# A modulation chunk of layer 1 multiplied between the layers, normalised rows kept by token halves, and an early place for an expert chunk

## The chip, the core and the metric

The kernel runs on one core of a Trainium2 chip. TensorE (PE in the rows) multiplies, VectorE (DVE), ScalarE (ACT) and GpSimd (POOL) do the rest, and SyncE (SP) issues nearly all loads from HBM to SBUF in program order; 16 DMA engines carry them. The metric is the time of one execution in microseconds, lower is better.

## What is computed

Two layers over 256 latent tokens and 256 context tokens of width 1024, in float32. Each layer, cut to what matters here:

```python
mod = silu(c) @ w_ada[l] + b_ada[l]            # six vectors of 1024: sh1 sc1 gt1 sh2 sc2 gt2
h  = modulate(rms_norm(x, g_mix[l]), sh1, sc1)     # hc: the same for the context, with c_ctx
a_b, a_c, a_x, na_q, na_k, na_v, sw_q, sw_k, sw_v, ga, gb, gc = split_in(h @ w_in[l])
o_a = a_b * short_conv(a_c * a_x, conv_w[l])
o_b = neighbourhood_attention(...)             # latent queries, local latent keys and all context keys
o_c = window_attention(...)
x = x + gt1 * merge_branches((o_a, o_b, o_c), (ga, gb, gc), w_branch[l], w_out[l])
x = x + gt2 * expert_choice_ffn(modulate(rms_norm(x, g_ffn[l]), sh2, sc2), ...)   # 16 experts
```

In layer 0 the context rows go through all of it; in layer 1 (the last) they are needed only for keys and values.

## The kernel before, in words

`make_plan` writes the program as a list of steps for each layer, and every engine walks through that list and does its part of each step. Semaphores order the engines; `blk_ready` counts the PSUM tiles that TensorE has finished, `split_lo` the weight blocks that have been split.

**Dense products.** Weights come by DMA into a ring. A block of 128 output channels is split into two float32r parts (ScalarE casts, L1373; VectorE subtracts, L1614), and each product is three matmuls, L2053 to L2055: high by high, high by low, low by high. Splits run two blocks ahead.

**Modulation.** The 6144 columns of w_ada of a layer are twelve chunks of 512. A chunk is two loads of 1 MB, multiplied by `modulation` (L1952; four products for each load, in four column groups), copied by VectorE (L1617), turned by four transposes (L2005) and added into the table MOD. Chunks 4 and 5 are gt1. In layer 1, chunks 4 to 9 are multiplied during the window attention and just after it, and chunks 10 and 11 in the routing step, which is also where the router's scores are formed (`window_load`, `window_ada`, kind "route").

**Between the layers.** The last expert's rows are added to X (L1874), ScalarE squares X, and the rows are normalised (XN). Then for each of eight slices of channels four transposes (L2020), the modulation by ScalarE (L1400) and the split into HH and HL by VectorE (L1641, L1642) make the moving operand of the dense products. The slices are the steps "trmod"; five go ahead, the others between the first products.

**SBUF places.** The ring has eight slots of 2 MB (128 partitions of 16 KB). In layer 1 slots 0 to 2 carry the streamed dense weights, a place after the other, and the load that doesn't fit before the end of slot 2 goes to the start (`Plan.load`). Slots 6 and 7 hold HH and HL while the layer needs them. Experts use eleven places: the eight slots, 8 (the split buffers), 9 (two halves in X and MRG, named spare) and 10 (turned_rows and a piece of CONST).

**Expert chunks.** Each expert has six chunks of 2 MB (gate, up, down, two halves each), 96 for a layer, in a fixed order. Chunk c goes to place `ORDER[l][c % NSL[l]]`, so the list ORDER gives both the places and the order of the first eleven loads. A chunk is loaded when its place is free:

```python
for c in range(len(early), NSL[l]):
    j = ORDER[l][c]
    if j < STREAM[l]:
        expert_load(*[o for a, b, o in P.occupants if a < SLOT * (j + 1) and SLOT * j < b and o.expert is None])
    else:
        expert_load(Step(used_tile=out_done))
```

The first chunks (`early`) are loaded ahead: one between the layers, two near the end of the attention, three when the last branch product is done (`dense_done`). For the slots 0 to 2 the condition is that whatever dense weights lie in that slot have been split (`split_lo`) or multiplied (`blk_ready`). From chunk 11 on a load waits for the use of the chunk that had its place (kind "moe"). `wait_released` (L1139 to L1149) writes these waits into SP's program, and since SP works in order, a load whose wait is not met holds all loads behind it.

**Order of SP's loads.** It follows the plan: a load stands where the plan makes it, and the ring place decides what it waits for.

Of the kernel before, what the change touches and what calls it, by code (L numbers as in the profile page):

```python
# [23 lines left out]
SEQ = 256  # L24
CTX = 256
TOK = SEQ + CTX
# [27 lines left out]
COL = dict(ab=0, ac=512, ax=1024, nq=1536, nk=2048, nv=2560, sq=3072, sk=3584, sv=3712, gate=3840)  # L54
SH1, SC1, GT1, SH2, SC2, GT2V = range(6)


# [38 lines left out]
class Step:  # L96

    def __init__(self, ac_tile=None, act=None, after_expert=None, arrive=None, arrived=None, at=None, b=None, bank=None, before=None, bias=None, buffer=None, casts=None,  # L100
                 bias_before=None, blk=None, br=None, c_tile=None, chunk=None, code=None, col=None, d=None, d_tile=None,
# [6 lines left out]
        self.ac_tile = ac_tile  # L108
        self.act = act
        self.after_expert = after_expert  # L110
        self.arrive = arrive
# [168 lines left out]
def ksteps(P, b):  # L280
    return [("k", b, k) for k in range(b.kk)]
# [6 lines left out]
def make_plan():  # L288
# [68 lines left out]
    def ada(l, c, loaded=None, buffer=0):  # L357
# [14 lines left out]
        return go  # L372

    def window_load(l, c):

        return l, c, [P.load([(0, (4, 512), ("w_ada", l, 512 * c, 512, 4 * r, 4))]) for r in range(2)]
# [12 lines left out]
    for l in range(DEPTH):  # L389
# [29 lines left out]

        turns = turn_steps(0, KD if l else KD // 2)  # L420

        def col_chunk(name, l=l):
            return [P.load([(0, (8, 256), ("w_in", l, COL[name] + 256 * r, 256))]) for r in range(2)]
        ac_tiles = []
        for name in ("ac", "ax", "ab"):
            ch = first_ac if l == 0 and name == "ac" else col_chunk(name)
# [288 lines left out]
        if last:  # L715
            for _ in range(3):
                expert_load(dense_done)
# [121 lines left out]
def hybrid_dit_kernel(nc, A, out):  # L839
# [7 lines left out]
    with ctx:  # L847
# [698 lines left out]
        def _(dve):  # L1546
# [53 lines left out]
            for l in range(DEPTH + 1):  # L1600
                for s in P.steps[l]:
# [13 lines left out]
                    elif kind == "ada":  # L1615
                        dve.wait_ge(blk_ready, s.tile.ready)
                        nc.vector.tensor_copy(MB[s.buffer][:], BLK[s.tile.bank][:]).then_inc(dve_evicted, 1)  # L1617
                    elif kind == "ada2":
                        if s.v == GT2V:
# [19 lines left out]
                    elif kind == "trmod":  # L1639
                        dve.wait_ge(act_evicted, s.tile.act)  # L1640
                        link(nc.vector.tensor_copy(HH[:, s.k, :], FT[s.k % 2][:]))  # L1641
                        nc.vector.tensor_tensor(HL[:, s.k, :], FT[s.k % 2][:], HH[:, s.k, :].bitcast(f32), ALU.subtract).then_inc(ht_ready, 1)  # L1642
                    elif kind == "done":
# [290 lines left out]
        def _(pe):  # L1934
# [23 lines left out]
            for l in range(DEPTH):  # L1958
                first_block = True
                for s in P.steps[l]:  # L1960
# [10 lines left out]
                    elif kind == "ada":  # L1971
                        modulation(s)
                    elif kind == "xt":
                        pe.wait_ge(dve_evicted, s.blk.out_tile.dve)
# [47 lines left out]
                    elif kind == "k" and s.blk.out == "nv":  # L2022
# [7 lines left out]
                        hi, lo = HH[:, kd, 128 * tt:128 * tt + 128], HL[:, kd, 128 * tt:128 * tt + 128]  # L2030
                        wh, wl = natural(WH[b.buffer][:])[:, j, :], natural(WL[b.buffer][:])[:, j, :]
# [6 lines left out]
                    elif kind == "k":  # L2038
# [11 lines left out]
                        hi, lo = {"h": (HH, HL), "m": (MH[l], ML[l]), "o0": (OH[l][0], OL[l][0]), "o1": (OH[l][1], OL[l][1]),  # L2050
                                  "o2": (OH[l][0], OL[l][0])}[b.src]
                        t, wh, wl = BLK[b.tile.bank][:, 0:b.n], WH[b.buffer][:, k, :], WL[b.buffer][:, k, :]
                        mm(t, wh, hi[:, k, 0:b.n], start=k == 0, stop=False)  # L2053
                        mm(t, wh, lo[:, k, 0:b.n], start=False, stop=False)  # L2054
                        last = mm(t, wl, hi[:, k, 0:b.n], start=False, stop=k == b.kk - 1)  # L2055
                        if k == b.kk - 1:
# [268 lines left out]
```

## Time and profile before

| | |
|---|---|
| median of 3 runs | 1836.38 us (1835.15 to 1837.97) |
| profiled execution, its own time | 1836.14 us |
| span in its profile | 1834.3 us |
| mean granted TensorE clock | 0.976 |
| TensorE busy | 1686.4 us, 92% |
| VectorE, ScalarE, GpSimd busy | 42%, 26%, 6% |
| DMA | 543.83 MB, mean 296 GB/s |

Busy time is an average over stages with different limits: the two attention parts and the two expert parts alternate, and each has to be read on its own. The slices of the page show which is which: where DMA moves some 426 GB/s the experts are being streamed. Layer 1 begins near 1031 us, its window attention ends near 1300, its routing is at 1374 to 1390, and its experts run from 1390 to the end.

### The profile page before, as it was taken

What the parts mean: (1) busy time and instruction counts of PE and PEld (TensorE: products, weight loads), DVE (VectorE), ACT (ScalarE), POOL (GpSimd) and SP (SyncE); (2) the same over time, 40 slices, a digit from 0 to 9 for tenths busy, and PEclk for the clock granted to TensorE, in tenths of its full rate; (3) what the DMA queues carried; (4) which work ended last, traced back from release to release, by engine and by line L of the source; (5) the groups of instructions that cost most, each with busy time, mean ns of one, the idle gap of its engine ahead of it and who ended that gap; (6) DMA issues with size and microseconds to landing.
All of it is one profiled execution on the core that took longest, in us unless ns stands there. A gap on an engine that the chain in (4) does not pass through costs nothing.

```text
span 1834.3 us, 26452 instructions
## 1 busy us (share of the span) xinstructions
PE 1686.4 (92%) x10822; PEld 974.9 (53%) x10822; DVE 765.9 (42%) x1742; ACT 476.6 (26%) x1048; POOL 109.5 (6%) x149
## 2 busy tenths in 40 slices
PE   5999999999998999999998799999999998787876
PEld 3887777776664333333232498877882332222222
DVE  3455566665424233332323665577753222111111
ACT  4224455552133100000000535555441000000001
POOL 1101210000001000000000012200000000000000
PEclk9999999999998999999999999999999999999988
DMA  9533231127778999999999774247899999999997
GB/s 351 159 92 95 84 92 58 37 79 262 268 274 350 409 428 427 428 428 427 428 427 427 275 226 132 76 132 261 284 366 381 426 426 426 427 424 426 426 426 288
DMA packets 149987, 543.83 MB, mean 296 GB/s; under 512 B 10026, under 2 KB 88304, under 8 KB 124652
## 3 DMA queue, kind: packets, MB, share of 16 engines
q1 hardware_dynamic: 147056, 535.35, 74.5%
q0 software_dynamic: 2400, 6.16, 1.3%
q8 instruction: 87, 1.43, 0.3%
q10 hardware_dynamic: 412, 0.64, 0.1%
q14 instruction: 32, 0.26, 0.0%
HBM read 539.13 MB, written 2.98 MB: 296 GB/s over the span
## 4 chain that ended last, share of the span: by engine, by line
PE 67%; DMA 25%; DVE 3%; ACT 2%; SPq 1%; issue 1%; POOL 0%; DVEq 0%; ACTq 0%
PE bank L2193 19%; PE bank L2053 11%; PE bank L2054 10%; PE bank L2055 10%; DMA ring<-in_w_exp_gate 8%; DMA ring<-in_w_exp_down 8%; DMA ring<-in_w_exp_up 5%; DMA spare<-in_w_exp_gate 3%; PE bank L1952 2%; PE bank L2082 2%; PE bank L2106 2%; PE bank L2167 2%; PE bank L2092 2%; PE bank L2222 1%; DMA ring<-in_w_in 1%
## 5 line engine op out<-in xcount | busy, mean ns | idle before, releaser
L2193 PE MATMUL bank<-ring,XEP 128*32 128x256 f32 (+1 forms) x2384 | 385.3, 618 | 32.0 <-DMA ring<-in_w_exp_gate 15.5
L2053 PE MATMUL bank<-HH,WH 128*128 128x512 f32 (+1 forms) x800 | 286.4, 358 | 4.8 <-DVE HL L1642 4.0
L2054 PE MATMUL bank<-HL,WH 128*128 128x512 f32 (+1 forms) x800 | 275.4, 344 | 0.0
L2055 PE MATMUL bank<-HH,WL 128*128 128x512 f32 (+1 forms) x800 | 274.9, 344 | 0.0
L2193 PEld LDWEIGHTS bank<-ring,XEP 128*32 128x32 f32 (+1 forms) x2384 | 114.7, 130 | 272.3 <-issue 226.4
L1614 DVE TENSOR_TENSOR WL<-ring,WH 128x1024 fp32r<-128x1024 f32 (+1 forms) x172 | 184.6, 1076 | 139.9 <-ACT WH L1373 139.1
L1874 DVE TENSOR_TENSOR X<-X,bank 128x512 f32<-128x512 f32 x184 | 113.9, 681 | 185.9 <-PE bank L2222 100.2
L1373 ACT CAST WH<-ring 128x1024 fp32r<-128x1024 f32 (+1 forms) x172 | 158.0, 926 | 126.4 <-PE bank L2055 64.7
L2193 PE MATMUL bank<-ring,HIDT 128*32 128x256 f32 (+1 forms) x1232 | 153.0, 479 | 31.1 <-DMA ring<-in_w_exp_down 31.1
L2053 PEld LDWEIGHTS bank<-HH,WH 128*128 128x128 f32 x800 | 151.7, 190 | 50.0 <-issue 26.7
L2055 PEld LDWEIGHTS bank<-HH,WL 128*128 128x128 f32 x800 | 151.8, 190 | 18.5
L2054 PEld LDWEIGHTS bank<-HL,WH 128*128 128x128 f32 x800 | 152.1, 190 | 16.0
L2193 PEld LDWEIGHTS bank<-ring,HIDT 128*32 128x32 f32 (+1 forms) x1232 | 56.1, 123 | 110.4 <-issue 73.7
L1521 ACT ACTIVATE HIDT<-bank 128x512 f32<-128x512 f32 (+1 forms) x32 | 15.7, 490 | 373.4 <-PE bank L2255 373.4
L1909 DVE TENSOR_TENSOR HID<-TH,bank 128x512 f32<-128x512 f32 (+1 forms) x32 | 17.7, 554 | 212.9 <-issue 204.7
L1860 DVE TENSOR_TENSOR YE<-bank,GT 128x512 f32<-128x512 f32 (+1 forms) x32 | 17.8, 558 | 208.5 <-PE bank L2193 208.5
L1515 ACT ACTIVATE TH<-bank 128x512 f32<-128x512 f32 (+1 forms) x32 | 15.7, 490 | 282.3 <-PE bank L2193 282.3
L2053 PE MATMUL bank<-OH,WH 128*128 128x512 f32 (+1 forms) x192 | 67.7, 353 | 1.6 <-issue 0.8
L1295 POOL TENSOR_TENSOR XEP<-XEP,MOD 128x512 f32<-128x512 f32 (+1 forms) x32 | 25.8, 828 | 666.1 <-DVE XEP L1852 666.1
L2054 PE MATMUL bank<-OL,WH 128*128 128x512 f32 (+1 forms) x192 | 64.8, 338 | 0.0
L2055 PE MATMUL bank<-OH,WL 128*128 128x512 f32 (+1 forms) x192 | 64.7, 337 | 0.0
L1267 POOL DMA_DIRECT2D BIAS<-rpb_tiled x64 | 39.3, 619 | 353.6 <-DVE SM L1752 216.6
(251 smaller groups left out, 2050.8 us busy)
## 6 DMA issues: line engine op xcount, KB each, us to landing
ring<-in_w_exp_gate SPq DMA_DIRECT2D x55, 2048.0 KB, 31.0
ring<-in_w_exp_up SPq DMA_DIRECT2D x49, 2048.0 KB, 34.7
ring<-in_w_exp_down SPq DMA_DIRECT2D x48, 2048.0 KB, 36.3
ring<-in_w_ada SPq DMA_DIRECT2D x48, 1024.0 KB, 7.6
ring<-in_w_in SPq DMA_DIRECT2D x40, 1024.0 KB, 8.3
split_slot<-in_w_exp_up SPq DMA_DIRECT2D x8, 2048.0 KB, 29.1
split_slot<-in_w_exp_down SPq DMA_DIRECT2D x8, 2048.0 KB, 33.3
ring<-in_w_in SPq DMA_DIRECT2D x28, 512.0 KB, 5.2
```

Of the source, the lines that this page charges most:

```text
L1267: pool.dma_start(BIAS[x.at][64 * rr:64 * rr + 64, :].rearrange("p (r k) -> p r k", r=4), toeplitz).then_inc(bias_in[x.bias % 2], 16)
L1373: nc.scalar.copy(natural(WH[b.buffer][:]) if b.out == "nv" else WH[b.buffer][:, 0:b.kk, :], w).then_inc(split_hi, 1)
L1614: nc.vector.tensor_tensor(wl, w, wh.bitcast(f32), ALU.subtract).then_inc(split_lo, 1)
L1874: nc.vector.tensor_tensor(xs, xs, ys, ALU.add).then_inc(x_added, 1)
L1952: last = mm(t[32 * j:32 * j + 32, :], CS[:, 4 * kk + j, :], w[:, j, :], start=kk == 0, stop=kk == 1, tile_position=(0, 32 * j))
L2053: mm(t, wh, hi[:, k, 0:b.n], start=k == 0, stop=False)
L2054: mm(t, wh, lo[:, k, 0:b.n], start=False, stop=False)
L2055: last = mm(t, wl, hi[:, k, 0:b.n], start=False, stop=k == b.kk - 1)
L2082: last = mm(SB_[x.u % 2][:, 0:x.nk], QS[x.p % 2][rows, qp, q0:q0 + 128], k, start=i == 0, stop=i == 2, tile_position=(64 * x.hh, 0))
L2092: last = nc.tensor.transpose(TB[x.u % 2][:, 128 * c:128 * c + 128], PB[x.u % 2][:, 128 * c:128 * c + 128], IDENT)
L2106: last = mm(PVB[64 * hh:64 * hh + 64, 0:SEQ], v, buf[:, hh, c, :], start=c == 0, stop=c == n - 1, tile_position=(0, 64 * hh))
L2193: last = mm(out_bank[tw * g:tw * g + tw, 0:nw], stationary(k), w[:, g::G] if spread else w[:, nw * g:nw * g + nw], start=k == 0, stop=k == ...
```

## The change

Chunk 4 of layer 1's w_ada is loaded between the two ac loads and multiplied in two halves, one before and one after the first five "trmod" steps; its copy and transposes follow the first two ac blocks. The window attention then has one chunk for each of its four head pairs (5, 6, 7, 8). HH and HL become views of one tensor HT whose outer index is the half of the tokens, so slot 7 holds only context rows, and the three dense readers and the writer are adapted. In ORDER place 7 moves up to second; chunk 1 is loaded there during the attention, and only two loads are left at `dense_done`.

```diff
-ORDER = [[2, 3, 6, 7, 4, 5, 8, 0, 1], [9, 4, 10, 3, 6, 7, 0, 5, 8, 1, 2]]
+ORDER = [[2, 3, 6, 7, 4, 5, 8, 0, 1], [9, 7, 4, 10, 3, 6, 0, 5, 8, 1, 2]]
...
+    def boundary_ada(l, c, pieces):
+        mm = P.tile(dve=True, bank=3)
+        for ch in pieces:
+            ch.used_tile = mm.ready
+        return Step(kind="ada", layer=l, l=l, v=c // 2, half=c % 2, chunk=pieces, tile=mm, buffer=0)
...
         def col_chunk(name, l=l):
-            return [P.load([(0, (8, 256), ("w_in", l, COL[name] + 256 * r, 256))]) for r in range(2)]
+            between = []
+            if last and name == "ac":
+                between = [(0, (4, 512), ("w_ada", l, 512 * GT1_0, 512, 4 * r, 4)) for r in range(2)]
+            first, second = [(0, (8, 256), ("w_in", l, COL[name] + 256 * r, 256)) for r in range(2)]
+            loaded = [P.load([part]) for part in [first] + between + [second]]
+            return loaded[:1] + loaded[-1:], loaded[1:-1]
...
+            first_ac, pieces = col_chunk("ac")
+            turns = turn_steps(0, 5)
+            boundary = boundary_ada(l, GT1_0, pieces)
+            turns += turn_steps(5, KD)
...
                 elif turns:
+                    P.add("ada_part", ada=boundary, halves=(0,))
                     P.steps[l] += turns[:5]
+                    P.add("ada_part", ada=boundary, halves=(1,))
...
                     run([("done", head), ("done", b)])
+                    P.add("ada_out", ada=boundary)
+                    turn_ada(boundary)
...
             sums = dpair(0, p)
+            if last and p == KB - 1:
+                expert_load(Step(used_tile=P.tiles))
             attention("na", p, info, atoms + sums)
...
-                now = ((4,), (5, 6), (7,), (8,))[p]
-                sums = sums[:mid] + [("call", ada(l, now[0]))] + sums[mid:] + [("call", ada(l, c)) for c in now[1:]]
+                sums = sums[:mid] + [("call", ada(l, GT1_0 + 1 + p))] + sums[mid:]
...
         if last:
-            for _ in range(3):
+            for _ in range(2):
                 expert_load(dense_done)
...
-        HH = sb("HH", [128, KD, TOK], R_HT, f32r)
-        HL = sb("HL", [128, KD, TOK], R_HT + 16384, f32r)
+        HT = sb("HT", [128, 2, 2, KD, SEQ], R_HT, f32r)
+        HH, HL = HT[:, :, 0, :, :], HT[:, :, 1, :, :]
...
+                        ft = FT[s.k % 2][:].rearrange("p (s t) -> p s t", s=2)
+                        link(nc.vector.tensor_copy(HH[:, :, s.k, :], ft))
+                        nc.vector.tensor_tensor(HL[:, :, s.k, :], ft, HH[:, :, s.k, :].bitcast(f32), ALU.subtract).then_inc(ht_ready, 1)
...
+                    elif kind == "ada_part":
+                        if 0 in s.halves:
+                            pe.wait_ge(x_added, ADD0[l] - ADDS[l - 1] + 4)
+                        modulation(s.ada, s.halves)
...
+                        if b.src == "h":
+                            t = t.rearrange("p (s t) -> p s t", t=SEQ)
+                            hi, lo = (part[:, 0:b.n // SEQ, k, :] for part in (HH, HL))
```

What the change does to the order of instructions is seen at three places.

SP at the end of layer 1's dense part, with the semaphores each load waits for (WRN is the router's weight, in_w_exp the expert chunks, split_slot place 8). Before:

```order
L1208 DMA WRN<-in_w_router 128x8x16 [waits blk_ready]
L1179 DMA ring<-in_w_exp_up 128x4096 [waits blk_ready]
L1179 DMA ring<-in_w_exp_gate 128x4096 [waits blk_ready] x2
L1188 DMA ring<-in_w_ada 128x4x512 [waits split_lo,blk_ready,chunk_used] x4
L1179 DMA ring<-in_w_exp_up 128x4096 [waits split_lo]
L1179 DMA ring<-in_w_exp_up 128x4096 [waits blk_ready]
L1179 DMA split_slot<-in_w_exp_down 128x4096 [waits blk_ready]
L1179 DMA ring<-in_w_exp_down 128x4096 [waits blk_ready,split_lo]
L1179 DMA ring<-in_w_exp_gate 128x4096 [waits blk_ready,split_lo]
```

And in the changed kernel:

```order
L1242 DMA WRN<-in_w_router 128x8x16 [waits blk_ready]
L1213 DMA ring<-in_w_exp_gate 128x4096 [waits blk_ready] x2
L1222 DMA ring<-in_w_ada 128x4x512 [waits blk_ready,split_lo,chunk_used] x2
L1222 DMA ring<-in_w_ada 128x4x512 [waits blk_ready,split_lo] x2
L1213 DMA ring<-in_w_exp_up 128x4096 [waits blk_ready,split_lo]
L1213 DMA ring<-in_w_exp_up 128x4096 [waits blk_ready]
L1213 DMA split_slot<-in_w_exp_down 128x4096 [waits blk_ready]
L1213 DMA ring<-in_w_exp_down 128x4096 [waits split_lo,blk_ready]
L1213 DMA ring<-in_w_exp_gate 128x4096 [waits blk_ready]
```

One load fewer stands ahead of w_ada, and the first expert load after w_ada, that of slot 0, waits for split_lo alone before and for blk_ready too now.

TensorE between the layers (YE and STB are the last expert's rows, CS the conditioning, XN the normalised rows). Before:

```order
L2193 MATMUL bank<-ring,HIDT_142 64x512 x8
L2222 MATMUL bank<-YE,STB_146 128x512 x8
L2020 MATMUL bank<-CONST,XN 128x128 x20
L2053 MATMUL bank<-HH,WH_80 128x256
L2054 MATMUL bank<-HL,WH_80 128x256
```

And in the changed kernel:

```order
L2239 MATMUL bank<-ring,HIDT_141 64x512 x8
L2268 MATMUL bank<-YE,STB_145 128x512 x8
L1990 MATMUL bank<-ring,CS 32x512 x4
L2062 MATMUL bank<-CONST,XN 128x128 x20
L1990 MATMUL bank<-ring,CS 32x512 x4
L2099 MATMUL bank<-HT,WH_79 128x256
L2100 MATMUL bank<-HT,WH_79 128x256
```

Four products with CS now stand on either side of the first twenty transposes.

TensorE in the window attention, first head pair (PB are the probabilities). Before:

```order
L2055 MATMUL bank<-OH_60,WL_84 128x256
L1952 MATMUL bank<-ring,CS 32x512 x8
L2092 MATMUL bank<-CONST,PB_90 128x128 x4
L2092 MATMUL bank<-CONST,PB_91 128x128 x4
L2082 MATMUL bank<-dup,QS_66 128x512 x6
```

And in the changed kernel:

```order
L2101 MATMUL bank<-OH_60,WL_83 128x256
L2138 MATMUL bank<-CONST,PB_89 128x128 x4
L2138 MATMUL bank<-CONST,PB_90 128x128 x4
L2128 MATMUL bank<-dup,QS_66 128x512 x6
```

The eight products are gone from there, one group fewer in this attention.

## Rows read from the trace of the kernel before

**Rows 1.** The page: span, and GB/s in 40 equal slices.

```profile
span 1834.3 us, 26452 instructions
...
GB/s 351 159 92 95 84 92 58 37 79 262 268 274 350 409 428 427 428 428 427 428 427 427 275 226 132 76 132 261 284 366 381 426 426 426 427 424 426 426 426 288
```

**Rows 2.** Windows: stretch, length, busy us by engine (instructions), granted clock, DMA share, GB/s.

```profile
1412.00:1810.00 398.00, 332.34 (x3185) 122.09 (x3177) 69.60 (x150) 19.84 (x49) 7.13 (x12) 0.94 1.01 426
...
1680.00:1695.00 15.00, 9.51 (x104) 3.66 (x100) 0.84 (x2) 0.76 (x2) 0.00 (x0) 0.91 1.02 430
```

**Rows 3.** Waits of TensorE, 1410 to 1815 us: in total, times, longest.

```profile
PE bank L2193 <- DMA ring<-in_w_exp_down: 23.1, 14, 2.7
```

**Rows 4.** Timeline of SP before layer 1's experts: start, length, what, count.

```profile
1339.70 0.91 SPq L1179 DMA_DIRECT2D ring<-in_w_exp_gate  x2
1341.16 15.61 SPq L1188 DMA_DIRECT2D ring<-in_w_ada  x4
1359.93 10.02 SPq L1179 DMA_DIRECT2D ring<-in_w_exp_up  x2
...
1380.31 0.33 SPq L1179 DMA_DIRECT2D ring<-in_w_exp_down  x1
1382.90 0.33 SPq L1179 DMA_DIRECT2D ring<-in_w_exp_gate  x1
1392.32 2.14 SPq L1179 DMA_DIRECT2D spare<-in_w_exp_gate  x2
```

**Rows 5.** Timeline of VectorE: the last split of the layer's dense weights.

```profile
1358.62 1.22 DVE L1614 TENSOR_TENSOR WL<-ring,WH 128x1024 fp32r<-128x1024 f32 x1 [2.35 <-ACT WH L1373]
```

**Rows 6.** Timeline of TensorE in the routing step: w_ada chunks 10 and 11.

```profile
1375.09 1.94 PE L1952 MATMUL bank<-ring,CS 128*32 128x512 f32 x8
...
1378.20 4.52 PE L1952 MATMUL bank<-ring,CS 128*32 128x512 f32 x24
```

**Rows 7.** Windows around the first loads of the experts, and at the end.

```profile
1338.70:1357.50 18.80, 17.27 (x136) 15.92 (x134) 10.07 (x14) 8.21 (x14) 2.49 (x4) 1.00 1.02 402
...
1382.90:1815.00 432.10, 362.39 (x3426) 132.94 (x3429) 78.53 (x174) 24.87 (x59) 9.51 (x16) 0.95 1.00 421
1815.00:1823.00 8.00, 5.49 (x76) 1.90 (x76) 0.42 (x1) 0.00 (x0) 0.00 (x0) 0.94 0.36 144
...
1392.00:1394.00 2.00, 2.00 (x24) 0.71 (x20) 0.00 (x0) 0.00 (x0) 0.00 (x0) 1.00 0.47 90
```

**Rows 8.** The page's DMA issues: count, size of each, us to landing.

```profile
ring<-in_w_exp_gate SPq DMA_DIRECT2D x55, 2048.0 KB, 31.0
```

**Rows 9.** Timeline of TensorE, window attention: chunk 4 (sixteen records for eight products).

```profile
1229.47 1.92 PE L1952 MATMUL bank<-ring,CS 128*32 128x512 f32 x16
```

**Rows 10.** Timeline of TensorE between the layers: last scatter, first transposes.

```profile
1029.84 2.00 PE L2222 MATMUL bank<-YE,STB 32*128 32x512 f32 x16 [0.80 <-DVE YE L1860]
1040.07 4.21 PE L2020 MATMUL bank<-CONST,XN 128*128 128x128 f32 x20 [8.24 <-ACT XN L1336]
```

**Rows 11.** VectorE's lines 1641 and 1642: ns min/median/max, first and last start.

```profile
L1641 DVE CAST HH<-FT x16: 418/426/429, 27.1 to 1050.2; 128x512 fp32r<-128x512 f32 x16
...
L1642 DVE TENSOR_TENSOR HL<-FT,HH x16: 691/692/694, 27.6 to 1050.7; 128x512 fp32r<-128x512 f32 x16
```

**Rows 12.** Window between the layers.

```profile
1037.00:1043.50 6.50, 3.43 (x16) 3.46 (x17) 5.03 (x14) 4.75 (x11) 0.00 (x0) 0.50 0.58 193
```

**Rows 13.** Timelines of SP, TensorE and VectorE around the last neighbourhood head pair.

```profile
1154.26 9.91 SPq L1188 DMA_DIRECT2D ring<-in_w_in  x2
...
1181.01 0.96 PE L2082 MATMUL bank<-KS,QS 64*128 64x512 f32 x6
...
1213.32 1.23 DVE L1614 TENSOR_TENSOR WL<-ring,WH 128x1024 fp32r<-128x1024 f32 x1
```

**Rows 14.** Timelines of VectorE and ScalarE near the end of the branch products.

```profile
1323.06 1.22 DVE L1614 TENSOR_TENSOR WL<-ring,WH 128x1024 fp32r<-128x1024 f32 x1
...
1334.40 1.05 ACT L1373 CAST WH<-ring 128x1024 fp32r<-128x1024 f32 x1 [0.60 <-PE bank L2055]
```

More of the change, by code:

```diff
@@ L55 @@
 SH1, SC1, GT1, SH2, SC2, GT2V = range(6)
+GT1_0 = 2 * GT1
 def last_in_slot(l, i):
@@ L96, with __init__ @@
 class Step:
-    def __init__(self, ac_tile=None, act=None, after_expert=None, arrive=None, arrived=None, at=None, b=None, bank=None, before=None, bias=None, buffer=None, casts=None,
+    def __init__(self, ac_tile=None, act=None, ada=None, halves=None, after_expert=None, arrive=None, arrived=None, at=None, b=None, bank=None, before=None, bias=None, buffer=None, casts=None,
                  bias_before=None, blk=None, br=None, c_tile=None, chunk=None, code=None, col=None, d=None, d_tile=None,
@@ L109, in __init__ @@
         self.act = act
+        self.ada = ada
+        self.halves = halves
         self.after_expert = after_expert
@@ L372, in ada, with turn_ada, turn @@
         return go
+    def boundary_ada(l, c, pieces):
[3 more added lines that the diff above has]
+        return Step(kind="ada", layer=l, l=l, v=c // 2, half=c % 2, chunk=pieces, tile=mm, buffer=0)
+    def turn_ada(s):
+        def turn():
+            s.out = [P.tile(dve=True)]
+            P.mods += 1
+            P.add("ada2", l=s.l, v=s.v, half=s.half, out=s.out, tile=s.tile, buffer=s.buffer)
+        P.deferred.append(turn)
     def window_load(l, c):
@@ L418, in turn_steps @@
             return [Step(kind="trmod", layer=l, which=0, k=k, ntt=4, tile=P.tile(act=True), mods=P.mods, hts=8 * l + k) for k in range(first, end)]
-        turns = turn_steps(0, KD if l else KD // 2)
         def col_chunk(name, l=l):
-            return [P.load([(0, (8, 256), ("w_in", l, COL[name] + 256 * r, 256))]) for r in range(2)]
+            between = []
[4 more added lines that the diff above has]
+            return loaded[:1] + loaded[-1:], loaded[1:-1]
+        boundary = None
+        if l == 0:
+            turns = turn_steps(0, KD // 2)
+        else:
+            first_ac, pieces = col_chunk("ac")
+            turns = turn_steps(0, 5)
+            boundary = boundary_ada(l, GT1_0, pieces)
+            turns += turn_steps(5, KD)
         ac_tiles = []
         for name in ("ac", "ax", "ab"):
-            ch = first_ac if l == 0 and name == "ac" else col_chunk(name)
+            ch = first_ac if name == "ac" else col_chunk(name)[0]
             for i in range(KB):
@@ L1617, in _ @@
                         nc.vector.tensor_copy(MB[s.buffer][:], BLK[s.tile.bank][:]).then_inc(dve_evicted, 1)
+                    elif kind == "ada_out":
+                        dve.wait_ge(blk_ready, s.ada.tile.ready)
+                        nc.vector.tensor_copy(MB[s.ada.buffer][:], BLK[s.ada.tile.bank][:]).then_inc(dve_evicted, 1)
                     elif kind == "ada2":
@@ L1640, in _ @@
                         dve.wait_ge(act_evicted, s.tile.act)
-                        link(nc.vector.tensor_copy(HH[:, s.k, :], FT[s.k % 2][:]))
-                        nc.vector.tensor_tensor(HL[:, s.k, :], FT[s.k % 2][:], HH[:, s.k, :].bitcast(f32), ALU.subtract).then_inc(ht_ready, 1)
+                        ft = FT[s.k % 2][:].rearrange("p (s t) -> p s t", s=2)
+                        link(nc.vector.tensor_copy(HH[:, :, s.k, :], ft))
+                        nc.vector.tensor_tensor(HL[:, :, s.k, :], ft, HH[:, :, s.k, :].bitcast(f32), ALU.subtract).then_inc(ht_ready, 1)
                     elif kind == "done":
@@ L2029, in _ @@
                                 pe.wait_ge(act_evicted, b.ac_tile.act)
-                        hi, lo = HH[:, kd, 128 * tt:128 * tt + 128], HL[:, kd, 128 * tt:128 * tt + 128]
+                        hi, lo = HH[:, tt // 2, kd, 128 * (tt % 2):128 * (tt % 2) + 128], HL[:, tt // 2, kd, 128 * (tt % 2):128 * (tt % 2) + 128]
                         wh, wl = natural(WH[b.buffer][:])[:, j, :], natural(WL[b.buffer][:])[:, j, :]
@@ L2049, in _ @@
                             first_block = k < KD - 1 or b.i == 0
-                        hi, lo = {"h": (HH, HL), "m": (MH[l], ML[l]), "o0": (OH[l][0], OL[l][0]), "o1": (OH[l][1], OL[l][1]),
-                                  "o2": (OH[l][0], OL[l][0])}[b.src]
                         t, wh, wl = BLK[b.tile.bank][:, 0:b.n], WH[b.buffer][:, k, :], WL[b.buffer][:, k, :]
-                        mm(t, wh, hi[:, k, 0:b.n], start=k == 0, stop=False)
-                        mm(t, wh, lo[:, k, 0:b.n], start=False, stop=False)
-                        last = mm(t, wl, hi[:, k, 0:b.n], start=False, stop=k == b.kk - 1)
+                        if b.src == "h":
+                            t = t.rearrange("p (s t) -> p s t", t=SEQ)
+                            hi, lo = (part[:, 0:b.n // SEQ, k, :] for part in (HH, HL))
+                        else:
+                            hi, lo = (part[:, k, 0:b.n] for part in {"m": (MH[l], ML[l]), "o0": (OH[l][0], OL[l][0]), "o1": (OH[l][1], OL[l][1]),
+                                                                    "o2": (OH[l][0], OL[l][0])}[b.src])
+                        mm(t, wh, hi, start=k == 0, stop=False)
+                        mm(t, wh, lo, start=False, stop=False)
+                        last = mm(t, wl, hi, start=False, stop=k == b.kk - 1)
                         if k == b.kk - 1:
```

## The prediction

> **What bounds the kernel now.** The page comes first [rows 1]: from about 1420 us almost to the end the 16 DMA engines move some 426 GB/s in every slice. The stretches of the last expert layer say whether that is the bound: from 1412 to 1810 us the mean is 426 GB/s, while in a late piece TensorE works 9.51 us of 15 [rows 2]. The waits of TensorE in that part agree: the longest in total is for expert weights still in flight [rows 3]. So from the moment the expert loads run without a gap, the end is set by how many bytes are left, and a load that starts late is paid in full.
>
> Next I read SP's own timeline in front of that stage [rows 4], because SP issues the loads in program order and a wait holds all behind it. The loads of slots 3, 6 and 7 come first (the last two from 1339.70), then the four of w_ada chunks 10 and 11 from 1341.16 to 1357, slots 0 and 5 from 1359.93, slot 8 behind them, slot 1 at 1380.31, slot 2 at 1382.90. Slot 0 was held by a weight split alone, which ends at 1359.84 [rows 5]. Slots 1 and 2 held the w_ada chunks, and go out just as TensorE's products with them end, the last at 1382.72 [rows 6]. Call that moment T0; slot 2's issue shows it, 1382.90. Until then DMA was kept busy by the other slots: 402 GB/s from 1338.7 to 1357.5 [rows 7].
>
> **The change, part by part.**
>
> *Ring places, and so slot 0.* The two additional loads between the layers and the dropped pair later shift every place in the three-slot ring. Reading the plan's load rules for the changed kernel, w_ada chunk 10 lands in slot 2 and chunk 11 in slot 0. In the order list slot 0 still stands ahead of slots 5, 8, 1 and 2. The order of SP shows it: the slot 0 load now waits for blk_ready as well, and four loads that could go stand behind it. In the changed kernel chunks 6 to 10 of the experts therefore start only at T0. What is issued before is two slots (4.2 MB), w_ada (4.2 MB) and the remainder of w_out, about 9 MB, at 402 GB/s some 22 us after 1338.7: DMA runs dry near 1360 and stands still for some 23 us.
>
> The price goes by bytes left at T0. Before: 421 GB/s for 432.1 us is 181.9 MB, and 144 GB/s for 8 us 1.2 MB more [rows 7], together 183.1 MB. After: chunks 0 to 5 have landed, 90 of 96 are left, each 2048 KB (2.097 MB) [rows 8], 188.7 MB, and the 0.5 MB of g_final: 189.3 MB. With the slow last 1.2 MB as before, 188.1 MB at 426 GB/s take 441.5 us in place of 432.1: **+9.4 us**. This already credits two things: the chunk that now comes in the attention stage (one of the six landed), and the gaps of before just after T0, where DMA stood for want of a free slot (90 GB/s at 1392 to 1394 [rows 7]); with five empty slots at T0 there are none. The rate is the uncertain part: one per cent is 4.4 us, and I allow half of that, 2 us, each way. An empty queue also has to start. The nearest row is the load issued at 1392.32, after which DMA carried only 90 GB/s until 1394: between 0 and 1.7 us, taken as **+1.0**.
>
> *Chunk 4 out of the window attention.* Its products took 1.92 us on TensorE [rows 9], where TensorE had next to no idle time, so they come off the path to T0: **-1.9** (ends -1.0, if another engine is late next, and -2.5). Its four transposes move with it, cost the same at the new place, and count as nothing. Chunks 5 and 6, once together, are spread; their number is unchanged.
>
> *Chunk 4 between the layers.* The first half, four products, goes into TensorE's wait for the normalised rows, from 1031.84 to 1040.07 [rows 10]: free, and if that cover were gone it would cost 1 us. The second half stands after five groups of transposes, ahead of the first products. Half of 1.92 us at the upper clock level is 0.96 us; at the lower level the row of eight gives 1.94 [rows 6]. Behind it waits the ramp, which is paced by VectorE: eight casts and subtractions of 426 and 692 ns are 9 us [rows 11], and TensorE has about 1 us of slack against them. The granted clock there was 0.50, the 1.2 GHz level, from 1037.0 to 1043.5 [rows 12], after TensorE had done nothing since 1031.84. If the first half kept it at 2.4 GHz, the transposes would finish earlier and the ramp start some 0.6 us sooner; if it does not, up to 1.0 us is lost. I take **-0.3**. By the Trainium skill (TensorE: Matmul & The Clock Gate, What's actually happening) the slow clock is the default and activity releases it; by that rule the sum would be 0.3 us lower, and no row here shows the clock behind such a piece of work in that wait.
>
> *Two megabytes more at the boundary.* They are queued in SP ahead of the second ac load. DMA was busy only 0.58 of 1037 to 1043.5 [rows 12], which covers them. The ab loads now wait for ring space until the ada products end, still ahead of the wait for ht_ready that already stands in SP's queue. Nothing.
>
> *Slot 7's early load in SP's queue.* It waits for the product ahead of the last neighbourhood scores, which begin at 1181.01; before, the next loads went out from 1154.26, and the first is split at 1213.32 [rows 13]. Some 4 MB in 32 us: covered. If that cover went, every microsecond would count. The first w_out load now waits for the split that ends at 1324.28, and its cast is at 1334.40 [rows 14]; 2.1 MB take about 5 us, so it too is covered.
>
> *Rows by token halves.* Products of layer 0 read 512 columns as two runs, and VectorE writes two runs. The ends are nothing, and, if the casts fell from 426 ns to the 692 of the subtraction [rows 11], 8 x 0.27 = 2.1 us in each layer's ramp. I take nothing, since each run is still 256 contiguous words.
>
> **Sum.** +9.4 + 1.0 - 1.9 - 0.3 = **+8.2 us**. The profiled execution took 1836.14 us, so it would be 1844.3; the median of the three runs is 0.24 above that execution, and I forecast **1844.5 us**, 0.4% slower. With the ends: rate 2 us each way, start -1.0 to +0.7, attention +0.9 to -0.6, ramp +1.3 to -0.3, rows up to +4.2. Not all at once, that gives 1841 to 1850.
>
> **The rivals.**
>
> *The early chunk pays in full: faster.* Place: SP's load of slot 0. If it went out before DMA ran dry (1360 is the point that decides), loading would be unbroken from 1339 to the end with one chunk less in it: 2.097 MB at 426 GB/s is 4.9 us, with the 2.2 us of TensorE 7.1, so 1829. For it: the saturated tail [rows 2]. Against: the new wait in SP's order, and the 90 GB/s at 1392 [rows 7], which show that the slots were full at the first release even before. The Trainium skill's rule is on this side (DMA: Bandwidth & Descriptors, Rules for kernel authors: issue a DMA early, wait for it late). By it the sum would be 1829; the rows say that the load behind it is later by more than it is early. Chance 0.06.
>
> *TensorE's lead hides the late loads: no change.* Chunk 6 is not wanted until six chunks are done, and TensorE could work from what has landed. If the end were TensorE's, only the 2.2 us count: 1834. For it: TensorE is busy 332 of 398 us [rows 2], so it is not far behind. Against: it waits for weights all along the tail [rows 3] and DMA has no gap in which to catch up. A load of slot 0 that was not held, but found the slots full at the first release, gives about the same 1834. Chance 0.07.
>
> *More than that: above 1850,* if the two-run rows cost what the far end says and the ramp loses as well. Chance 0.04.
>
> **How the numbers follow.** The forecast has 0.83; its own range 1841 to 1850 holds nearly all of that, which makes 8 in 10, and so it is the range. A measurement of this kernel tells about 0.2%, 3.7 us, from no change: faster 0.06, same 0.07, slower 0.87 (the forecast and the last rival).
>
> **What would show it.** In SP's timeline the first up load after the w_ada ones at about 1381, together with the end of the last ada product, and the next four right behind it; a hole of some 20 us in DMA before that, where there was none; 426 GB/s from then on without the dip at 1392. One ada group of sixteen products fewer in the window attention, and two halves around the transposes between the layers. The forecast is wrong if slot 0's load goes out near 1360, if DMA keeps moving through 1365 to 1380, or if the tail shows TensorE without waits for weights.

## The result, and the profile after

The changed kernel takes 1846.07 us (median of 4 runs, 1844.01 to 1847.17) against 1835.81 us (4 runs) before: a ratio of 1.0056 with a 95% interval of 1.0043 to 1.0069, so 8 to 13 us slower. The profiled execution has a span of 1845.3 us, 11.0 more than before. The page answers to [rows 1]:

```profile
span 1845.3 us, 26445 instructions
...
GB/s 352 156 91 95 83 92 58 59 74 275 264 276 342 410 428 427 427 427 428 428 427 425 305 190 131 66 234 200 291 199 425 427 425 426 425 426 426 425 427 296
```

One slice is 46.1 us. The row of before reads 284 366 381 426 in the slices 29 to 32; now it reads 291 199 425 427: in slice 30, ahead of the last expert layer, DMA carries little more than half of what it did, and after it the rate is 426 at once. SP's timeline there (start, length, what, count) answers to [rows 4]:

```profile
1338.87 11.27 SPq L1222 DMA_DIRECT2D ring<-in_w_ada  x4
1381.79 0.81 SPq L1213 DMA_DIRECT2D ring<-in_w_exp_up  x2
1382.65 0.43 SPq L1213 DMA_DIRECT2D split_slot<-in_w_exp_down  x1
1383.19 0.47 SPq L1213 DMA_DIRECT2D ring<-in_w_exp_down  x1
1383.83 0.36 SPq L1213 DMA_DIRECT2D ring<-in_w_exp_gate  x1
```

Between the w_ada loads and 1381.79 SP issues nothing; then five expert loads leave within 2.4 us. The first of them is that of slot 0, and TensorE's timeline of the routing step shows what released it:

```profile
1376.73 4.87 PE L1990 MATMUL bank<-ring,CS 128*32 128x512 f32 x24
1381.53 1.98 PE L2163 MATMUL bank<-MBW,CONST 128*128 128x512 f32 x4
```

The last product with w_ada ends at 1381.60, where before it ended at 1382.72 [rows 6]. The load that it frees leaves at 1381.79; this moment is called the release below (1382.90 before). The windows of the same stretch (length, busy us of PE, PEld, DVE, ACT and POOL with counts, granted clock, DMA share, GB/s) answer to [rows 7] and [rows 2]:

```profile
1358.00:1360.00 2.00, 2.00 (x19) 2.00 (x19) 0.80 (x2) 0.00 (x0) 0.00 (x0) 1.00 1.03 380
1360.00:1362.00 2.00, 1.66 (x14) 1.42 (x14) 0.00 (x0) 1.71 (x3) 0.00 (x0) 1.00 0.20 75
1360.00:1380.00 20.00, 16.36 (x118) 10.75 (x121) 9.38 (x33) 9.87 (x24) 2.84 (x1) 0.85 0.02 9
...
1381.79:1384.00 2.21, 1.95 (x6) 0.60 (x5) 0.93 (x4) 0.47 (x1) 0.00 (x0) 1.00 0.67 133
...
1384.00:1386.00 2.00, 1.43 (x8) 0.57 (x8) 1.95 (x6) 0.00 (x0) 0.00 (x0) 1.00 0.95 401
...
1392.00:1394.00 2.00, 2.00 (x24) 0.60 (x16) 0.00 (x0) 0.00 (x0) 0.00 (x0) 1.00 0.94 401
...
1381.79:1826.00 444.21, 361.51 (x3418) 132.25 (x3417) 78.25 (x174) 24.42 (x58) 9.51 (x16) 0.94 1.01 424
1410.00:1820.00 410.00, 331.33 (x3164) 121.23 (x3160) 69.68 (x150) 19.84 (x49) 7.13 (x12) 0.94 1.01 426
1820.00:1826.00 6.00, 5.17 (x80) 2.53 (x72) 0.42 (x1) 1.80 (x3) 0.00 (x0) 1.00 1.02 407
```

DMA runs at its rate until 1360, all but stops there (9 GB/s to 1380), and starts at 1381.79. From there the loading phase lasts 444.2 us, up to 1826, where it lasted 432.1, up to 1815; the release is 1.1 us earlier. These two ends lie as far apart as the ends of the spans, so 12.1 less 1.1 gives 11.0 by the choice of the ends; a firmer mark, the last products that wait for weights, follows behind the experiments. The tail is as it was: 426 GB/s, and TensorE waits for weights in flight, 26.7 us for the largest group (1410 to 1826) against 23.1 (1410 to 1815) [rows 3].

```profile
PE bank L2239 <- DMA ring<-in_w_exp_down: 26.7, 16, 2.5
```

### The profile page after: what moved, and what is told of

Its sections match the earlier page's. It is cut to its first block, busy times and chain, and to the rows that moved or that the text cites. A ratio compares the mean times of both kernels' runs of the same rounds, so it can differ in the third digit from the quotient of the medians.

```text
span 1845.3 us, 26445 instructions
## 1 busy us (share of the span) xinstructions
PE 1687.4 (91%) x10822; PEld 975.1 (53%) x10822; DVE 765.1 (41%) x1742; ACT 476.6 (26%) x1048; POOL 109.2 (6%) x149
## 4 chain that ended last, share of the span: by engine, by line
PE 70%; DMA 24%; DVE 3%; ACT 2%; SPq 1%; issue 1%; POOL 0%; DVEq 0%; ACTq 0%
PE bank L2239 20%; PE bank L2099 11%; PE bank L2100 10%; PE bank L2101 10%; DMA ring<-in_w_exp_gate 10%; DMA ring<-in_w_exp_down 6%; DMA spare<-in_w_exp_gate 2%; DMA spare<-in_w_exp_up 2%; PE bank L1990 2%; DMA ring<-in_w_exp_up 2%; PE bank L2213 2%; PE bank L2128 2%; PE bank L2152 2%; PE bank L2138 2%; PE bank L2268 1%; DMA ring<-in_w_in 1%
## 5 line engine op out<-in xcount | busy, mean ns | idle before, releaser
L2099 PE MATMUL bank<-HT,WH 128*128 128x512 f32 (+1 forms) x800 | 285.7, 357 | 2.6 <-DVE HT L1680 2.2
L2100 PE MATMUL bank<-HT,WH 128*128 128x512 f32 (+1 forms) x800 | 275.2, 344 | 0.0
L2101 PE MATMUL bank<-HT,WL 128*128 128x512 f32 (+1 forms) x800 | 274.7, 343 | 0.0
L2099 PEld LDWEIGHTS bank<-HT,WH 128*128 128x128 f32 x800 | 151.5, 189 | 48.6 <-issue 26.9
L2101 PEld LDWEIGHTS bank<-HT,WL 128*128 128x128 f32 x800 | 151.7, 190 | 18.5
L2100 PEld LDWEIGHTS bank<-HT,WH 128*128 128x128 f32 x800 | 151.8, 190 | 15.9
```

Of the source, the lines that this page charges most:

```text
L2099: mm(t, wh, hi, start=k == 0, stop=False)
L2100: mm(t, wh, lo, start=False, stop=False)
L2101: last = mm(t, wl, hi, start=False, stop=k == b.kk - 1)
```

## The experiments

The theory (A): a held load stands in SP's queue ahead of loads that could go; DMA runs dry behind it; and each chunk that is not in at the release is paid in a stage that has no DMA time to spare. The rivals: the time is lost elsewhere (B), the early chunk is worth its bytes (C), rows in two runs cost time (D). All were timed in five rounds (5 to 11 runs each), e1 to e4 and e5 to e8 each beside 21 runs of the kernel before.

| | median, us | before, us | ratio (95%) |
|---|---|---|---|
| e1 held load last | 1834.11 | 1835.93 | 0.9990 (0.9981 to 0.9998) |
| e2 hold alone | 1847.99 | 1835.93 | 1.0066 (1.0053 to 1.0079) |
| e3 early chunk alone | 1835.38 | 1835.93 | 1.0000 (0.9991 to 1.0008) |
| e4 ada alone | 1844.57 | 1835.93 | 1.0049 (1.0035 to 1.0062) |
| e5 both halves first | 1843.85 | 1835.09 | 1.0048 (1.0035 to 1.0060) |
| e6 one load ahead | 1841.43 | 1835.09 | 1.0032 (1.0020 to 1.0045) |
| e7 = e1 and e5 | 1833.08 | 1835.09 | 0.9987 (0.9978 to 0.9996) |
| e8 slot 1 first | 1832.08 | 1835.09 | 0.9981 (0.9972 to 0.9990) |

**e1: undo the hold, keep the rest of the change.** On the changed kernel:

```diff
-ORDER = [[2, 3, 6, 7, 4, 5, 8, 0, 1], [9, 7, 4, 10, 3, 6, 0, 5, 8, 1, 2]]
+ORDER = [[2, 3, 6, 7, 4, 5, 8, 0, 1], [9, 7, 4, 10, 3, 6, 5, 8, 1, 2, 0]]
```

> The changed kernel with the last five places of layer 1's order list as 5, 8, 1, 2, 0, so that no load that could go stands behind the one that is held. Theory A, the held load of slot 0 costs the time: slots 5 and 8 are issued near 1369.6 as before and slot 1 right behind, two chunks (2.15 x 4.92 us) are in before the release near 1382 and DMA is already running (1.6 us), so 12 us of the changed kernel's 1846 go: 1834 (1832 to 1837). Rival B, the time is lost elsewhere (the ramp between the layers, the rows in two runs, the later expert stage itself): 1845 to 1847. Rival C, the early chunk pays its bytes as well once the hold is gone: 1829.

Measured 1834.11. SP's timeline, and two windows:

```profile
1366.79 0.34 SPq L1213 DMA_DIRECT2D ring<-in_w_exp_up  x1
1367.18 0.42 SPq L1213 DMA_DIRECT2D split_slot<-in_w_exp_up  x1
1367.71 10.11 SPq L1213 DMA_DIRECT2D ring<-in_w_exp_down  x2
1380.21 0.33 SPq L1213 DMA_DIRECT2D ring<-in_w_exp_gate  x1
```

```profile
1360.00:1370.00 10.00, 8.90 (x74) 8.26 (x72) 2.86 (x8) 4.89 (x14) 0.00 (x0) 1.00 0.25 76
1370.00:1382.00 12.00, 10.29 (x53) 2.74 (x52) 8.90 (x32) 4.88 (x9) 2.84 (x1) 0.72 1.00 427
```

Slots 5, 8 and 1 go from 1366.79, and DMA is at 427 GB/s from 1370 on. Twelve microseconds come back by the order of five loads, with the layout, the early chunk and the ada products all in place: B falls, and so does C.

**e2: the hold alone, on the kernel before.**

```diff
-ORDER = [[2, 3, 6, 7, 4, 5, 8, 0, 1], [9, 4, 10, 3, 6, 7, 0, 5, 8, 1, 2]]
+ORDER = [[2, 3, 6, 7, 4, 5, 8, 0, 1], [9, 4, 10, 3, 6, 7, 2, 0, 5, 8, 1]]
```

> The kernel before with one edit: place 2 moved ahead of 0, 5, 8 and 1 in layer 1's order list, so that a load held by the last w_ada product stands ahead of four that could go; no ada product, chunk or layout is changed. Theory A: six chunks landed at the release near 1382.9, as in the changed kernel, and DMA stands from about 1365: 12.1 us more than before, 1848 (1846 to 1850). Rival B, the hold is harmless: 1836.

Measured 1847.99. DMA runs dry later than in the changed kernel, since three expert loads stand ahead of w_ada here, as before, in place of two. Then it stands until the release and starts as in the changed kernel (windows), and the first loads behind w_ada leave at the release (SP's timeline):

```profile
1360.00:1370.00 10.00, 9.26 (x77) 8.78 (x75) 2.11 (x5) 5.66 (x16) 0.00 (x0) 1.00 0.71 261
1370.00:1382.00 12.00, 9.62 (x59) 3.59 (x62) 8.22 (x30) 4.57 (x10) 2.84 (x1) 0.72 0.00 0
...
1382.93:1385.00 2.07, 1.95 (x6) 0.61 (x5) 1.08 (x3) 0.48 (x1) 0.00 (x0) 1.00 0.61 142
1382.93:1826.00 443.07, 364.08 (x3406) 131.97 (x3405) 78.48 (x174) 23.21 (x57) 9.50 (x16) 0.93 1.01 424
```

```profile
1382.93 0.82 SPq L1179 DMA_DIRECT2D ring<-in_w_exp_up  x2
```

So the hold, with nothing else of the change, costs 12 us, and the loading phase behind it has the same 424 GB/s. From 1360 to 1370 DMA still carried 261 GB/s here and 17 in the changed kernel, and yet this run is not the cheaper one: the price goes by the chunks that are in at the release, six in both, and not by how long DMA stands.

**e3: layout and early chunk, no ada products moved.** Of the changed kernel the loads and steps of `boundary_ada` are left out, and the window attention has its four groups of chunks again:

```diff
-            if last and name == "ac":
+            if False:
...
-            boundary = boundary_ada(l, GT1_0, pieces)
...
-                    P.add("ada_part", ada=boundary, halves=(0,))
...
-                    P.add("ada_part", ada=boundary, halves=(1,))
...
-                    P.add("ada_out", ada=boundary)
-                    turn_ada(boundary)
...
-                sums = sums[:mid] + [("call", ada(l, GT1_0 + 1 + p))] + sums[mid:]
+                now = ((4,), (5, 6), (7,), (8,))[p]
+                sums = sums[:mid] + [("call", ada(l, now[0]))] + sums[mid:] + [("call", ada(l, c)) for c in now[1:]]
```

> The layout by token halves and the early load of slot 7 alone; the ada products stay in the window attention, so ring places and the hold are as before. Theory A, the number of slots and not the bytes limits what is in when the experts begin: 1834 to 1836.5, no more than 2 us of the chunk's 4.9 come back. Rival C, the early chunk pays its bytes: 1831. Rival D, rows in two runs cost time in both ramps: 1838 to 1840.

Measured 1835.38, no change. The windows show where the 4.9 us of the chunk went:

```profile
1360.00:1370.00 10.00, 9.26 (x77) 8.78 (x76) 1.87 (x5) 5.95 (x16) 0.00 (x0) 1.00 0.66 263
...
1390.00:1392.00 2.00, 2.00 (x24) 0.66 (x20) 0.09 (x1) 0.00 (x0) 0.01 (x1) 1.00 0.53 221
```

DMA now pauses ahead of 1370, waiting for slots 5 and 8 (263 GB/s over ten microseconds, 3.8 us lost at 426), and again when all slots are full, before the first release. The number of places limits what can be in when the experts begin, not the bytes. D falls by the time, and by the cast of the changed kernel, which takes what it took before [rows 11]:

```profile
L1679 DVE CAST HT<-FT x16: 419/426/429, 27.1 to 1051.6; 128x512 fp32r<-128x512 f32 x16
```

**e4: layout and ada products, no early chunk.**

```diff
-ORDER = [[2, 3, 6, 7, 4, 5, 8, 0, 1], [9, 7, 4, 10, 3, 6, 0, 5, 8, 1, 2]]
+ORDER = [[2, 3, 6, 7, 4, 5, 8, 0, 1], [9, 4, 10, 3, 6, 7, 0, 5, 8, 1, 2]]
...
-            if last and p == KB - 1:
-                expert_load(Step(used_tile=P.tiles))
...
-            for _ in range(2):
+            for _ in range(3):
                 expert_load(dense_done)
```

> The layout and the ada products between the layers alone; slot 7 is loaded after the branch products as before (three loads there), so chunks 0 to 5 are still the ones in front of the held load. Theory A: the early load only lengthens the standstill of DMA, so the time is that of the changed kernel, 1846 (1844.5 to 1847.5). Rival C, the early chunk is worth its 2.097 MB even behind the hold: 1851.

Measured 1844.57, at the near end of A and 6 us from C. DMA carried 219 GB/s from 1360 to 1370, so it stood for a shorter time than in the changed kernel (17 GB/s), and that brought no more than these times can tell. Whether the chunk comes early or not, six are in at the release.

**e5: the second half of the ada products ahead of the transposes too.**

```diff
+            boundary = boundary_ada(l, GT1_0, pieces)
             turns = turn_steps(0, 5)
-            boundary = boundary_ada(l, GT1_0, pieces)
...
-                    P.add("ada_part", ada=boundary, halves=(0,))
+                    P.add("ada_part", ada=boundary, halves=(0, 1))
                     P.steps[l] += turns[:5]
-                    P.add("ada_part", ada=boundary, halves=(1,))
```

> The changed kernel with both halves of the ada chunk between the layers ahead of the five groups of transposes (its tile is numbered first, nothing else). In the changed kernel the second half took 1.71 us at 1045.13, right ahead of the first products, at the lower clock level. Theory A, that half is the cost between the layers: the first product with the normalised rows starts 1.5 to 2 us earlier against the first transposes, but the ramp behind it is paced by VectorE, so 0.3 to 1.0 us arrive at the release near 1381.8: 1845.3 (1844 to 1846.5), with the 10 us of the hold still there. Rival, the second half costs nothing or its weights come too late: 1846 to 1847.

Measured 1843.85, just under the expected range, and 8.8 above its own before, where the changed kernel was 10.3 above its own; by these times alone the two cannot be told apart. The traces tell more. TensorE between the layers in the changed kernel, and in e5 (start, length, what, in brackets the idle time ahead and its releaser):

```profile
1030.45 2.00 PE L2268 MATMUL bank<-YE,STB 32*128 32x512 f32 x16 [0.79 <-DVE YE L1898]
1034.14 1.06 PE L1990 MATMUL bank<-ring,CS 128*32 128x512 f32 x8 [1.70 <-DVE X L1912]
1040.70 4.50 PE L2062 MATMUL bank<-CONST,XN 128*128 128x128 f32 x20 [5.49 <-ACT XN L1370]
1045.13 1.71 PE L1990 MATMUL bank<-ring,CS 128*32 128x512 f32 x8
1046.77 0.39 PE L2099 MATMUL bank<-HT,WH 128*128 128x256 f32 x1
```

```profile
1029.46 2.00 PE L2267 MATMUL bank<-YE,STB 32*128 32x512 f32 x16 [0.79 <-DVE YE L1897]
1033.16 1.93 PE L1989 MATMUL bank<-ring,CS 128*32 128x512 f32 x16 [1.70 <-DVE X L1911]
1039.71 3.84 PE L2061 MATMUL bank<-CONST,XN 128*128 128x128 f32 x20 [4.62 <-ACT XN L1369]
1043.30 0.36 PE L2098 MATMUL bank<-HT,WH 128*128 128x256 f32 x1
```

From the scatter to the first product with the rows: 16.3 us in the changed kernel, 13.8 in e5, 14.2 before [rows 10] (1044.03 less 1029.84). From the scatter to SP's first load of the held group: 351.3 us and 349.7 (1379.17 less 1029.46). But these 1.6 us do not all come from between the layers. The routing step starts with sixteen records for eight products with SHW, first in the changed kernel, then in e5, and e5's last ada products stand in the third row:

```profile
1368.16 1.87 PE L2035 MATMUL bank<-SHW,CONST 128*128 128x32 f32 x16
```

```profile
1366.54 1.87 PE L2034 MATMUL bank<-SHW,CONST 128*128 128x32 f32 x16
...
1375.24 3.74 PE L1989 MATMUL bank<-ring,CS 128*32 128x512 f32 x24
```

From the scatter to there it is 337.7 us in the changed kernel and 337.1 in e5, 0.6 apart: inside the 0.3 to 1.0 expected. The other runs with the halves around the transposes (e1, e4, e6) have 337.2 to 337.9, those with both ahead (e7, e8) 337.1 and 336.8. The other 1.0 us arises in the routing step, whose work the edit leaves alone: there the 24 records of ada products took 3.74 us in place of 4.87, and in the ten profiles they take from 3.27 (e8) to 4.87 (the changed kernel), as more or fewer of them run at the lower clock level: eight such records took 1.94 us in the routing step before [rows 6], and 1.06 between the layers of the changed kernel.

**e6: one load ahead of the hold.**

```diff
-ORDER = [[2, 3, 6, 7, 4, 5, 8, 0, 1], [9, 7, 4, 10, 3, 6, 0, 5, 8, 1, 2]]
+ORDER = [[2, 3, 6, 7, 4, 5, 8, 0, 1], [9, 7, 4, 10, 3, 6, 5, 0, 8, 1, 2]]
```

> The changed kernel with only slot 5 moved ahead of the held slot 0 (order 5, 0, 8, 1, 2). Theory A, every chunk that stands behind the hold and could have gone costs its own bytes: seven in place of six chunks in at the release, 4.92 us less than the changed kernel, 1841 (1840 to 1842.5); DMA still starts from an empty queue at the release. Rival, the hold costs a fixed amount whatever stands behind it (or an amount by queue order only): 1846 or 1834.

Measured 1841.43, 6.3 above its own before: between the changed kernel (10.3 above) and e1 (1.8 below), as a cost per held chunk wants and a fixed cost does not. The one chunk gives back 4.0 us by these times, with 4.9 expected.

**e7: e1 and e5 together.** The lines are those of e1 and e5:

```diff
-ORDER = [[2, 3, 6, 7, 4, 5, 8, 0, 1], [9, 7, 4, 10, 3, 6, 0, 5, 8, 1, 2]]
+ORDER = [[2, 3, 6, 7, 4, 5, 8, 0, 1], [9, 7, 4, 10, 3, 6, 5, 8, 1, 2, 0]]
...
-                    P.add("ada_part", ada=boundary, halves=(0,))
+                    P.add("ada_part", ada=boundary, halves=(0, 1))
                     P.steps[l] += turns[:5]
-                    P.add("ada_part", ada=boundary, halves=(1,))
```

> The edits of the first and the fifth experiment together (held load last, both ada halves first). Theory A: 1834.1 less the 0.3 to 1.0 us of the ramp, 1833.4 (1832 to 1834.5), the fastest so far. Rival, the two gains are the same microseconds: 1834.1.

Measured 1833.08. A gain over the kernel before is shown (0.04 to 0.22%). Against the runs of before beside them e7 is 2.0 us faster and e1 1.8, so that both gains add is not shown.

**e8: e7 with slot 1 ahead of 5 and 8.** Slot 1 is free first; the gain vector moves so that its place is not among the last used.

```diff
-ORDER = [[2, 3, 6, 7, 4, 5, 8, 0, 1], [9, 7, 4, 10, 3, 6, 5, 8, 1, 2, 0]]
+ORDER = [[2, 3, 6, 7, 4, 5, 8, 0, 1], [9, 7, 4, 10, 3, 6, 1, 5, 8, 2, 0]]
...
-        GF = sb("GF", [128, D], R_RING + 4 * SLOT)
+        GF = sb("GF", [128, D], R_RING + 8 * SLOT)
...
-                        sp.wait_ge(chunk_used, last_in_slot(DEPTH - 1, ORDER[DEPTH - 1].index(1)))
+                        sp.wait_ge(chunk_used, last_in_slot(DEPTH - 1, ORDER[DEPTH - 1].index(2)))
```

> As the seventh, with slot 1 (free from about 1358) ahead of slots 5 and 8 (free near 1368), and the gain vector at the end put in slot 2, so that it is not kept waiting by the last chunks. Theory A, all eleven slots are full when the experts begin whatever comes first, and only the short dip in DMA after the first release is at stake: DMA moves through 1358 to 1366, stands near 1388, and the time is that of the seventh within 1.2 us, 1832 to 1833.5. Rival C, loading earlier pays its bytes: 1829.

Measured 1832.08: the lowest median, 0.2% under the kernel before; that it beats e7 can't be told from these runs. Its windows:

```profile
1360.00:1370.00 10.00, 8.90 (x75) 8.36 (x73) 2.78 (x8) 4.97 (x14) 0.00 (x0) 1.00 0.64 238
...
1390.00:1392.00 2.00, 2.00 (x24) 0.71 (x20) 0.00 (x0) 0.00 (x0) 0.00 (x0) 1.00 0.81 209
```

The hole ahead of 1370 is partly filled (238 GB/s, 76 in e1), and DMA falls to 209 near 1391 instead, with every slot full. A load moved earlier is waited for again at the first release.

## Why the prediction was right, and where its terms were off

The direction, the place and the mechanism were as forecast. The sum was short: +8.2 forecast, 10.3 between the medians and 11.0 between the two profiles. The term for bytes and start was too small, and the ramp between the layers went the other way.

- **The hold.** Slot 0's load was forecast to leave at about 1381 with the last ada product, and four right behind it. It left at 1381.79, and the four within 2.4 us. DMA was to run dry near 1360 and stand 23 us; it stood from 1360 to 1381.8, some 21.5. e2 shows that a load held like this makes 12 us by itself.
- **Bytes and start: forecast +10.4, measured +12.8.** This is the term that was mis-sized. The last products of TensorE that wait for weights, before and now:

```profile
1820.58 0.64 PE L2193 MATMUL bank<-ring,HIDT 128*32 128x256 f32 x8 [0.61 <-DMA ring<-in_w_exp_down]
```

```profile
1832.28 0.64 PE L2239 MATMUL bank<-ring,HIDT 128*32 128x256 f32 x8 [0.61 <-DMA ring<-in_w_exp_down]
```

  From the release to there it was 437.7 us and is 450.5. Behind there 13.7 us were left before and 13.0 now; the granted clock was 0.52 from 1822 to 1824 before, and 1.00 from 1833 to 1835 now. Starting cost more than the 1.0: 133 GB/s for 2.21 us, then 401 for two, is 1.5 plus 0.1 us against 426. From the release to the last wait the windows have 421 GB/s, 189.7 MB by estimate where the sum had 189.3: another 0.9 us. "At 426 GB/s" does not hold to the end: 407 over the last 6 us takes 0.3. These are 1.8 of the 2.4 us; how the rest divides is open, since 1 GB/s in the mean over 450 us is already 1 us.
- **The release: forecast -2.2, measured -1.1.** Of this 0.6 is not the change's: the last scatter of layer 0 starts at 1030.45 here and at 1029.84 before, and in the ten profiles it lies between 1027.2 and 1030.6 with no relation to the edits. From that scatter the release is 1.7 us earlier (351.3 in place of 353.1), and the start of the routing step 2.1 us earlier: 337.7 in place of 339.8, from this row of before.

```profile
1369.64 1.87 PE L1993 MATMUL bank<-SHW,CONST 128*128 128x32 f32 x16
```

  The other 0.4 went in the routing step, which has the same work: its 24 records of ada products took 4.87 us where before they took 4.52 [rows 6]. So up to the routing step the forecast of -2.2 held in its sum, at -2.1, and divides otherwise than I had it.
- **The ramp between the layers: forecast -0.3, measured +0.3; this step went wrong in sign.** The first products started 2.1 us later against the scatter than before. I had the first half bring the upper clock back sooner; in this profile the clock stayed low longer, and the second half ran in that stretch, 1.71 us for four products where I had 0.96 at the upper level. Most of this was won back further on: at a product with the neighbourhood probabilities ahead of the window attention's first chunk, 190.1 us behind the scatter in place of 189.8, 0.3 us are left. Even this sign is not firm. At that product the three profiles without ada products between the layers have 189.3 to 189.9, the four with the halves around the transposes 189.7 to 190.3, the three with both halves ahead 189.2 to 189.5.
- **Window attention: forecast -1.9, measured -2.4.** That product ahead of the chunk starts at 1220.57 (1219.63 before, 0.9 us later, 0.6 of it the scatter's); behind the second place of chunks a product with the window's scores starts at 1268.73 (1270.22 before, 1.5 us earlier): 2.4 us are gone, 1.92 for the eight products (the sixteen of the prediction are records) and the rest with the four transposes that moved along. I had counted those as nothing since they cost as much between the layers; what they cost there is inside the +0.3 above and was not read by itself.
- **Covered costs.** They were covered. Slot 7's load left at 1193.89, some 12 us later than the prediction had read from the scores at 1181.01 [rows 13]: SP waited there 38.3 us in all, for a product. The w_in loads behind it went out at 1194.39 in place of 1154.26, and the split they feed is at 1214.25 (1213.32 before [rows 13], TensorE being 0.9 us later there). w_out's cast at 1332.91 waited for TensorE, not for DMA.
- **The rivals.** "The early chunk pays in full" gives 1829 when nothing holds slot 0. e1 and e3 removed the hold and came to 1834 and 1835, so even without the hold it was worth nothing, for the reason named against it: the slots are full. The Trainium skill (DMA: Bandwidth & Descriptors, Rules for kernel authors) says to issue a DMA early and wait for its semaphore late; this chunk was issued 150 us ahead and e3 is at 1.0000 of before, so here the rule did not decide: without the chunk in front of the experts DMA only waited there for places, at 263 GB/s from 1360 to 1370 where before it carried 409. "TensorE's lead hides the late loads" fell with e2; TensorE waits for weights all along the tail.

Not tried: freeing slots 0 or 2 of w_ada earlier, which would move the release itself.

## What to carry to other kernels

In a queue that issues in order, the position of a load whose wait ends last decides what all later ones cost: after each change that shifts ring places, look again at which load is held and put it behind those that can go. An earlier load pays only if more is in by it when the consuming stage begins; here the number of places set that (e3), so count the places that are full at that moment. Work put into an engine's wait is free only if it all fits there: the half that came behind the transposes cost some 0.6 us more than it would have inside (e5). And before a difference between two profiles is put down to an edit, read the same span in the runs that have the same code there.

## What the runs showed of the hardware

**The granted clock after a wait.** Between the layers TensorE falls to 0.50, the 1.2 GHz level, in all forms. How soon it is back differs, and not by the edit alone. Windows of before; of the changed kernel; of e6, which has the changed kernel's order here, with the row of its second half; of e5; and of e8, which has e5's order here:

```profile
1043.50:1050.00 6.50, 6.50 (x54) 6.22 (x52) 6.03 (x12) 5.92 (x12) 0.00 (x0) 0.97 0.02 4
```

```profile
1037.00:1043.50 6.50, 2.80 (x14) 2.83 (x15) 5.03 (x14) 5.10 (x11) 0.00 (x0) 0.50 0.64 199
1043.50:1050.00 6.50, 6.50 (x44) 4.73 (x43) 5.52 (x11) 4.95 (x11) 0.00 (x0) 0.77 0.76 232
```

```profile
1043.50:1050.00 6.50, 6.50 (x54) 5.50 (x53) 6.02 (x13) 5.66 (x12) 0.00 (x0) 0.97 0.96 305
```

```profile
1044.39 1.06 PE L1990 MATMUL bank<-ring,CS 128*32 128x512 f32 x8
```

```profile
1037.00:1043.50 6.50, 3.79 (x21) 3.81 (x22) 5.19 (x14) 4.99 (x10) 0.00 (x0) 0.74 0.51 160
1043.50:1050.00 6.50, 6.17 (x49) 5.58 (x47) 6.06 (x12) 5.91 (x13) 0.00 (x0) 1.00 0.87 287
```

```profile
1037.00:1043.50 6.50, 3.15 (x15) 3.18 (x16) 5.03 (x14) 5.02 (x11) 0.00 (x0) 0.64 0.58 180
1043.50:1050.00 6.50, 6.50 (x49) 6.50 (x48) 6.03 (x13) 5.64 (x12) 0.00 (x0) 0.83 0.96 314
```

The changed kernel and e6 do the same work up to there, 1.06 and 1.07 us of products in the wait, and have 0.77 and 0.97 in the second stretch; the second half took 1.71 us in the one and 1.06 in the other. e5 and e8 both put some 1.9 us into the wait, and have 1.00 and 0.83. The scatter ahead starts between 1029.5 and 1030.5 in these five. So the amount of work in the wait is not shown to set the moment; what sets it was not settled. The Trainium skill (TensorE: Matmul & The Clock Gate, What's actually happening) says that the slow clock is the default and that activity releases it. The traces agree that far: in these five the level falls in the wait and is back after products run again (0.97, 0.77, 0.97, 1.00 and 0.83 in the second stretch).

**An idle DMA queue's start** cost about 1.5 us here by estimate (133 GB/s over the first 2.21 us, against 426), and in e2 about 1.4 (142 GB/s over 2.07 us).
